# A streaming encoder step on eight cores: products and turns issued between panel products in the gated MLP, and five low halves of weight panels computed on GpSimd

## The chip, the cores and the metric

The kernel runs on the 8 cores of one Trainium2 chip as one program. Each core has a TensorE (PE in the rows; PEld is its weight load), a VectorE (DVE), a ScalarE (ACT), a GpSimd (POOL) and a SyncE (SP), whose queue issues the loads. The time is device microseconds of the slowest core. All times in the text count from the start of the profiled core's span. The core in the profile is core 0 unless a group of rows says otherwise.

## The reference

One step of a two-layer encoder trunk. Layer 0 is FFN, even mixer (forgetting attention and RWKV-7), FFN. Layer 1 is FFN, gated MLP, FFN. All residual branches are normalised before and after. The change lies in the second layer, and in the passages between the stages:

```python
def rms_norm(x, g):
    y = xf * lax.rsqrt(jnp.mean(xf * xf, axis=-1, keepdims=True) + RMS_EPS)
    return y * g
def macaron_half(x, g_pre, g_post, w_in, w_out):
    return x + 0.5 * rms_norm(swiglu(rms_norm(x, g_pre), w_in, w_out), g_post)
def odd_mixer(h, w_in, ln_g, ln_b, w_s, b_s, w_out, is_prompt):
    u, v = jnp.split(jax.nn.gelu(h @ w_in, approximate=False), 2, axis=-1)
    v = layer_norm(v, ln_g, ln_b)
    wm = jnp.where(cpos[None, :] <= cpos[:, None], w_s, 0.0)     # 128 x 128, 8 groups
    sp = jnp.einsum('gts,bnsgc->bntgc', wm, vg) + b_s            # spatial products
    return (u * sp) @ w_out, v
# x = x + rms_norm(odd_mixer(rms_norm(x, g2)), g3), then the next macaron_half
```

D_MODEL and the gated width are 1024, D_FF is 2816, everything is fp32.

## The kernel before

**Data.** Each core owns one tile of 128 tokens from the even mixer's output on. A weight comes from HBM in panels of 128 x 2048 fp32 (1 MB). To keep fp32 accuracy a panel is split: `hi` is the panel rounded to fp32r, by ScalarE (`act_split`, line 459), and `lo` is panel minus `hi`, by VectorE (`dve_split`, line 473, names `w_lo<-raw,w_hi`; `act_memory` and `x` in the place of `raw` are other raw slots). A panel is four blocks of 512 columns. Each block takes three products on TensorE (`three`, line 497): high by high, high by low, low by high. Where an activation's low half comes late, `low_last` (lines 507 and 510) puts the four products that need it behind the other eight of a panel, which need both halves of the panel itself.

**Stages.** After even_in (13 panels, a part of the mixer) come even_out (4 panels), ffn1 and ffn2 (33 each), gm_in (8), gm_out (4) and ffn3 (33). gm_in and gm_out are the gated MLP. The panels go round 6 raw slots (`raw_slot`) and 5 pairs of `hi` and `lo` (`hi_slot`). SP issues the loads in order, and waits for each until the low half of the panel that had its slot is done (`sp_panels`, line 432). `EARLY` are two panels of even_in whose low halves GpSimd computes (line 465).

**Order.** It is written out by hand, engine by engine, with a semaphore for each hand-over. Inside `act_…` and `dve_…` functions, `upto(i)` issues all splits up to panel i that have not been issued, so the place of an `upto` call sets where a split stands among the engine's other work. TensorE's functions wait for `lo_ready(pe, i)` before panel i.

**A passage** stands between two stages; the four here are even_out to ffn1, ffn1 to ffn2, ffn2 to gm_in and gm_out to ffn3. At its end TensorE turns x times the next gain (`pe_turn_x`, line 748, name `xn`; x times gain is `dve_next_x`, line 729), the last panels' products follow, then 7 warm-up products (line 515), and then the products of the halves with a diagonal of scales (`pe_turn_halves`, line 762), which opens the next stage. For these VectorE needs the root of the mean square: ScalarE squares the second half (`act_post_half`, line 681) and takes the root (line 688), VectorE inverts it (line 697) and multiplies it into the identity (`dve_scales`, line 743, `scales<-ident,stat`). Three panels of the next stage are split ahead of that (`AHEAD_SPLITS = 3`): on ScalarE ahead of the second squares, on VectorE ahead of the inverse. Later in the passage VectorE adds the branch to x (line 719, two SBUF tensors), ScalarE squares the new x and GpSimd takes the root of that (`pool_pre_root`, lines 630 and 632).

**The gated MLP.** `pe_gmlp` has four products of two panels each, q = 0 and 1 for v, 2 and 3 for u (h is the panel of a pair). v is normalised by VectorE (line 2614). Behind q = 2 come the spatial products (line 2520) and the spread of a gain, then q = 3. VectorE multiplies u by spatial plus bias in eight groups (`gated`, line 2590), TensorE turns the first four (`turn(0)`) behind q = 3, ScalarE copies the turned half (`turned`, line 2555) and VectorE takes its low half (line 2595). Then come gm_out's four panels, panels 0 and 1 for the first half, 2 and 3 for the second; `before(m)` puts other work ahead of panel m.

Of the kernel before, what the change touches and what calls it, by code (L numbers as in the profile page):

```python
# [26 lines left out]
F32 = mybir.dt.float32  # L27
F32R = mybir.dt.float32r
ALU = mybir.AluOpType
# [192 lines left out]
def program(nc, io, ctx):  # L222
# [178 lines left out]

    EARLY = (FIRST["even_in"], FIRST["even_in"] + 1)

    def hi_slot(i):
# [4 lines left out]
    def lo_ready(eng, i):  # L409
        if i in EARLY:  # L410
            eng.wait_ge(s_plo, EARLY.index(i) + 1)
        else:
            eng.wait_ge(s_lo, i + 1 - sum(n < i for n in EARLY))

# [45 lines left out]

    def pool_even_lo(pool):
        for i in EARLY:
            slot = hi_slot(i)
            pool.wait_ge(s_hi, i + 1)
            pool.tensor_tensor(lo[slot][:, :], raw_slots[raw_slot(i)], hi[slot][:, :].bitcast(F32),
                               ALU.subtract).then_inc(s_plo, 1)

    def dve_split(dve, i):
        if i in EARLY:
            return  # L470
        slot = hi_slot(i)
        dve.wait_ge(s_hi, i + 1)
        dve.tensor_tensor(lo[slot][:, :], raw_slots[raw_slot(i)], hi[slot][:, :].bitcast(F32),  # L473
                          ALU.subtract).then_inc(s_lo, 1)
# [1807 lines left out]

    def pe_mixer_out(pe, stage, left, order, parts=range(4), low_ready=None, before=None):

        for m, n, half in order:
# [8 lines left out]
            for b in parts:  # L2294
                k = 4 * half + b
                mm = three(pe, ps[:, 4 + n, :], left(k), [a[:, b, :] for a in blocks(i)], k == 0, k == KD - 1)
            if parts[-1] == 3:
                mm.then_inc(s_mm, 1)
# [189 lines left out]
    def pe_gmlp(pe):  # L2488
# [3 lines left out]
        def turned(h):  # L2492
            return 2 * 2 + h + 1

        for q in range(4):
            for h in range(2):
# [8 lines left out]
                for b in range(4):  # L2505
                    k = 4 * h + b
                    mm = three(pe, ps[:, GM_BANK[q], :], [a[:, k, :] for a in (m_hi, m_lo)],
                               [a[:, b, :] for a in blocks(i)], k == 0, k == KD - 1)
                mm.then_inc(s_mm, 1)
            if q == 0:  # L2510
                pe_spread(pe, LN_B_ROW, 6)
            elif q == 1:
                pe.wait_ge(s_xup, TT + 3)
                pe_spread(pe, LN_G_ROW, 4)
            elif q == 2:
                pe.wait_ge(s_vb, 1)
                pe.wait_ge(s_gm, 16 * 2)
                pe.wait_ge(s_wm, 1)
                for g in range(KD):
                    mm = pe.matmul(ps[:, 4 + g // 4, g % 4 * P:(g % 4 + 1) * P], ws_t[:, g, :], v[:, g * P:(g + 1) * P],  # L2520
                                   start=True, stop=True)
                mm.then_inc(s_sp, 1)
                pe_spread(pe, gain_row(3, POST_GAIN), 0)

        def turn(half):
            pe.wait_ge(s_gated, 4 * half + 4)
            for g in range(4 * half, 4 * half + 4):
                mm = pe.transpose(ps[:, 6 + g // 4, g % 4 * P:(g % 4 + 1) * P], u[:, g * P:(g + 1) * P], ident[:, :])
            mm.then_inc(s_gtr, 1)

        def before(m):
# [4 lines left out]
            elif m == 2:  # L2536
                pe.wait_ge(s_ghi, 2)
            elif m == 3:
                pe_spread(pe, gain_row(3, PRE_GAIN), 6)
                pe_turn_x(pe, 3)  # L2540

        turn(0)
# [3 lines left out]
        pe_mixer_out(pe, "gm_out", left, ((2, 0, 1), (3, 1, 1)), low_ready=lambda e: e.wait_ge(s_glo, 2), before=before)  # L2546

    def act_gmlp(act, upto):
# [38 lines left out]
    def dve_gmlp(dve, upto):  # L2587
# [82 lines left out]
    def _(pool):  # L2670
# [8 lines left out]
        pool.memset(g_post[0:1, 0:P], 1.0).then_inc(s_const, 1)  # L2679
        pool_even_lo(pool)  # L2680
# [39 lines left out]
    def _(pe):  # L2720
# [6 lines left out]
        for t in range(2):  # L2727
# [6 lines left out]
        pe_mixer_out(pe, "even_out", mixed, ((2, 0, 1), (3, 1, 1)), low_ready=lambda e: e.wait_ge(s_rwd, len(V)),  # L2734
                     before=lambda m: pe_turn_x(pe, 0) if m == 3 else None)
        pe_turn_halves(pe, 0)
# [152 lines left out]
```

## Time and the profile before

| | |
|---|---|
| median of 3 runs, us | 1063.89 (1061.73 to 1064.56) |
| the profiled execution, us | 1061.9 |
| its span, core 0 (the slowest), us | 1060.0 |
| the other cores' spans, us | 1052.1 to 1057.7 |
| busy share of core 0: TensorE, VectorE, ScalarE, GpSimd | 95%, 56%, 48%, 8% |
| bytes moved by DMA, mean rate | 182.16 MB, 172 GB/s |

The profiled execution is one run with the profiler; between its span and its time lie 1.9 us. A timeline row gives the start, the duration, the engine with line and operation, out <- in with partitions x elements, and in brackets how long the engine stood idle just before and what ended that. Rows of one kind that follow one another are merged with their count. fp32 products of `ident`, `scales` and the spatial weights show as two matmul records each.

### The profile page before, as it was taken

To read this page: it belongs to the slowest core of one execution; us is meant where nothing else is said; L and a number is where in the kernel's file an instruction comes from. 1 tells how busy PE (TensorE), PEld (TensorE's weight loads), DVE (VectorE), ACT (ScalarE), POOL (GpSimd) and SP (SyncE) were. 2 spreads that over 40 slices of the span, in tenths; PEclk is the share of its full clock that TensorE was granted. 3 is DMA by queue.
4 is the path that set the end of the run, shared out by engine and by line. 5 is a ranking of instruction groups with operands and counts; after the bars stand their busy time and mean duration, and the time that the engine had idled before them with its cause. 6 is when DMAs were issued, how large, how long until landed. Compare 5 with 4: busy or idle time off the path is not lost.

```text
span 1060.0 us, 17363 instructions; the slowest of 8 cores (1052.1 to 1060.0 us)
## 1 busy us (share of the span) xinstructions
PE 1005.0 (95%) x7522; PEld 820.9 (77%) x7522; DVE 596.3 (56%) x652; ACT 509.3 (48%) x584; POOL 86.1 (8%) x99
## 2 busy tenths in 40 slices
PE   6999999999999989999998888999999999979997
PEld 5888888888888779778786766788777878767875
DVE  4333232323212274735356652689888888768885
ACT  5332222323121343553255433567776777666774
POOL 0000000000000130130131322010001000101000
PEclk9999999999999989999999898899999999999999
DMA  7323223232322234212224102869999999958993
GB/s 218 119 80 121 98 82 117 80 119 80 105 94 87 112 109 144 81 42 80 82 82 141 42 3 82 281 235 327 342 345 328 333 343 345 326 175 292 330 339 135
DMA packets 28091, 182.16 MB, mean 172 GB/s; under 512 B 4151, under 2 KB 4935, under 8 KB 6894
## 3 DMA queue, kind: packets, MB, share of 16 engines
q1 hardware_dynamic: 28014, 181.04, 49.8%
q8 instruction: 60, 0.98, 0.4%
q14 instruction: 17, 0.14, 0.0%
HBM read 179.17 MB, written 1.86 MB: 171 GB/s over the span
## 4 chain that ended last, share of the span: by engine, by line
PE 78%; DVE 8%; DMA 5%; ACT 5%; issue 3%; POOL 1%; SPq 0%; DVEq 0%; ACTq 0%; POOLq 0%
PE ps L497 64%; DVE w_lo L473 4%; DMA raw<-in_panels 4%; ACT w_hi L459 2%; PE ps L1758 1%; DMA act_memory<-in_panels 1%; PE ps L507 1%; PE ps L1740 1%; PE ps L1749 1%; PE ps L762 1%; PE ps L2321 1%; PE ps L510 1%; PE ps L1767 0%; PE ps L1341 0%; PE ps L638 0%
## 5 line engine op out<-in xcount | busy, mean ns | idle before, releaser
L473 DVE TENSOR_TENSOR w_lo<-raw,w_hi 128x2048 fp32r<-128x2048 f32 x85 | 194.2, 2289 | 128.4 <-ACT w_hi L459 128.4
L459 ACT ACTIVATE w_hi<-raw 128x2048 fp32r<-128x2048 f32 x86 | 164.0, 1913 | 191.8 <-PE ps L497 188.5
L497 PE MATMUL ps<-act_hi,w_hi 128*128 128x512 f32 (+2 forms) x504 | 190.3, 378 | 4.5 <-DVE act_lo L652 4.5
L497 PE MATMUL ps<-act_lo,w_hi 128*128 128x512 f32 (+2 forms) x504 | 188.2, 373 | 0.0
L497 PE MATMUL ps<-act_hi,w_lo 128*128 128x512 f32 (+2 forms) x504 | 188.1, 373 | 0.0
L473 DVE TENSOR_TENSOR w_lo<-act_memory,w_hi 128x2048 fp32r<-128x2048 f32 x56 | 126.9, 2288 | 18.6 <-ACT w_hi L459 18.6
L497 PEld LDWEIGHTS ps<-act_hi,w_hi 128*128 128x128 f32 x504 | 96.9, 192 | 21.8 <-issue 5.6
L497 PE MATMUL ps<-w_hi,m_hi 128*128 128x512 f32 x272 | 110.5, 406 | 1.6 <-DVE w_lo L473 1.4
L497 PEld LDWEIGHTS ps<-act_lo,w_hi 128*128 128x128 f32 x504 | 96.9, 192 | 16.7 <-issue 0.7
L497 PEld LDWEIGHTS ps<-act_hi,w_lo 128*128 128x128 f32 x504 | 96.7, 192 | 16.4
L459 ACT ACTIVATE w_hi<-act_memory 128x2048 fp32r<-128x2048 f32 x56 | 105.9, 1914 | 4.0 <-DMA act_memory<-in_panels 3.9
L497 PE MATMUL ps<-w_hi,m_lo 128*128 128x512 f32 x272 | 107.6, 395 | 0.0
L497 PE MATMUL ps<-w_lo,m_hi 128*128 128x512 f32 x272 | 107.4, 395 | 0.0
L912 DVE TENSOR_TENSOR silu_hid<-silu_hid,ps 128x512 f32<-128x512 f32 x22 | 15.1, 688 | 130.3 <-PE ps L497 130.3
L497 PE MATMUL ps<-w_hi,hid_hi 128*128 128x512 f32 x176 | 68.8, 391 | 1.6 <-DVE w_lo L473 1.6
L497 PE MATMUL ps<-w_hi,hid_lo 128*128 128x512 f32 x176 | 68.5, 389 | 0.0
L497 PE MATMUL ps<-w_lo,hid_hi 128*128 128x512 f32 x176 | 68.5, 389 | 0.0
L497 PEld LDWEIGHTS ps<-w_hi,m_hi 128*128 128x128 f32 x272 | 51.5, 189 | 13.6 <-DVE w_lo L473 2.2
L497 PEld LDWEIGHTS ps<-w_hi,m_lo 128*128 128x128 f32 x272 | 51.5, 189 | 11.9
L497 PEld LDWEIGHTS ps<-w_lo,m_hi 128*128 128x128 f32 x272 | 51.7, 190 | 10.4
L497 PE MATMUL ps<-w_hi,ht_hi 128*128 128x512 f32 x132 | 53.5, 406 | 1.0 <-DVE w_lo L473 1.0
L497 PE MATMUL ps<-w_hi,ht_lo 128*128 128x512 f32 x132 | 52.0, 394 | 0.0
(347 smaller groups left out, 1490.1 us busy)
## 6 DMA issues: line engine op xcount, KB each, us to landing
raw<-in_panels SPq DMA_DIRECT2D x87, 1024.0 KB, 6.3
act_memory<-in_panels SPq DMA_DIRECT2D x56, 1024.0 KB, 10.8
x<-in_panels SPq DMA_DIRECT2D x18, 1024.0 KB, 11.3
x<-in_x SPq DMA_DIRECT2D x4, 512.0 KB, 8.5
k_cache<-in_k_cache SPq DMA_DIRECT2D x2, 1024.0 KB, 5.9
v_cache<-in_v_cache SPq DMA_DIRECT2D x2, 1024.0 KB, 8.4
consts<-in_consts SPq DMA_DIRECT2D x1, 928.0 KB, 7.2
g_post<-in_norm_g SPq DMA_DIRECT2D x1, 512.0 KB, 12.8
```

Source lines behind the costliest of these rows:

```text
L459: act.activation(hi[slot][:, :], raw_slots[raw_slot(i)], ACT.Copy).then_inc(s_hi, 1)
L473: dve.tensor_tensor(lo[slot][:, :], raw_slots[raw_slot(i)], hi[slot][:, :].bitcast(F32), ALU.subtract).then_inc(s_lo, 1)
L497: mm = pe.matmul(out, left[a], right[b], start=(first and n == 0), stop=(last and n == 2))
L507: pe.matmul(out, left(b)[0], right(b)[n], start=(first and b == n == 0), stop=False)
L510: mm = pe.matmul(out, left(b)[1], right(b)[0], start=False, stop=(last and b == 3))
L762: mm = pe.matmul(ps[:, 6 + half, k * P:(k + 1) * P], yp[:, at:at + P], scales[:, :], start=False, stop=True, skip_group_check=True)
L912: dve.tensor_tensor(hid[:, j % 2, :], silu[:, j % 2, :], ps[:, j % 2 * 4 + 2, :], ALU.mult).then_inc(s_hid, 1)
L1740: mm = pe.matmul(ps[part(c), h, part(j)], lt[rows, part(hh)], t_inv[rows, part(hh)], start=True, stop=True)
L1749: mm = pe.matmul(ps[part(other(h, c)), 1 + h, 2 * P + 32 * j:2 * P + 32 * j + 32], q_inv[part(c), part(hh)], level_half(y1[part(c), part(h ...
L1758: mm = pe.matmul(ps[part(c), 3, 32 * hh:32 * hh + 32], y1[part(c), part(hh)], level_half(q_inv[part(c), part(hh)], lv, Q_SIDE), start=True ...
L2321: mm = pe.transpose(ps[:, 2 + B % 2, c * P:(c + 1) * P], hid1[:, B % 2, c * P:(c + 1) * P], ident[:, :])
```

## The change

Three edits go together.

*Five more low halves on GpSimd.* `POOL_LO` extends `EARLY` by the third panel of ffn1, ffn2, gm_in and ffn3, which is the last of the three that are split ahead in each passage, and by panel 1 of gm_out. VectorE skips them, and who needs them waits on GpSimd's semaphore. GpSimd issues each ahead of the root of its passage, the one of gm_out behind the root for v.

*The gated MLP's order.* The spatial products and the gain's spread move from behind q = 2 to behind the first panel of q = 3, `turn(0)` from behind q = 3 to between the third and the last block of q = 3's second panel. ScalarE splits gm_out's panels 0 and 1 ahead of the gain's copy, copies the first turned half ahead of the GELU of the last product, and loads the square root's table later. VectorE takes the low half of the first turned half ahead of the last four gated groups, and gm_out's panel 3 ahead of x times gain.

*The turn of x* of two passages (even_out to ffn1, gm_out to ffn3) moves from ahead of the stage's last panel into it, behind its second block.

```diff
+    POOL_LO = EARLY + (FIRST["ffn1"] + 2, FIRST["ffn2"] + 2, FIRST["gm_in"] + 2, FIRST["gm_out"] + 1, FIRST["ffn3"] + 2,)
...
     def lo_ready(eng, i):
-        if i in EARLY:
-            eng.wait_ge(s_plo, EARLY.index(i) + 1)
+        if i in POOL_LO:
+            eng.wait_ge(s_plo, POOL_LO.index(i) + 1)
...
+    def pool_split(pool, i):
+        slot = hi_slot(i)
+        pool.wait_ge(s_hi, i + 1)
+        pool.tensor_tensor(lo[slot][:, :], raw_slots[raw_slot(i)], hi[slot][:, :].bitcast(F32),
+                           ALU.subtract).then_inc(s_plo, 1)
...
     def dve_split(dve, i):
-        if i in EARLY:
+        if i in POOL_LO:
             return
...
+        def spatial():
+            pe.wait_ge(s_vb, 1)
...
+            mm.then_inc(s_sp, 1)
+            pe_spread(pe, gain_row(3, POST_GAIN), 0)
...
+                    if (q, h, b) == (3, 1, 2):
+                        turn(0)
                 mm.then_inc(s_mm, 1)
+                if (q, h) == (3, 0):
+                    spatial()
...
-                pe_turn_x(pe, 3)
+        def within(m, b):
+            if (m, b) == (3, 1):
                 pe_turn_x(pe, 3)
...
         gelu(u[:, 0:512], 2, s_u)
+        upto(G0 + 9)
         act_spread(act, 3, POST_GAIN)
-        upto(G0 + 8)
+        turned(0)
         gelu(u[:, 512:1024], 3, s_u)
-        turned(0)
-        table(act, SQRT)
-        upto(G0 + 9)
+        upto(G0 + 10)
         turned(1)
         act_spread(act, 3, PRODUCT_GAIN)
+        table(act, SQRT)
...
         upto(G0 + 8)
+        turned(0)
         dve.wait_ge(s_u, 2)
         for g in range(4, KD):
             gated(g)
-        turned(0)
-        upto(G0 + 9)
+        upto(G0 + 10)
         turned(1)
-        upto(G0 + 10)
+        upto(G0 + 11)
         dve_next_x(dve, 3)
...
         for o in range(OUTS - 1):
+            pool_split(pool, FIRST[("ffn1", "ffn2", "gm_in", "ffn3")[o]] + 2)
             pool_pre_root(pool, o)
             if o == 2:
                 pool_gm_root(pool)
+                pool_split(pool, FIRST["gm_out"] + 1)
```

GpSimd's program from the end of the mixer on, as a difference (+ is the changed kernel; L630 and L632 are the two parts of a passage's root, the line of the clearing of `ws_t` and of v's root shifts by the edit):

```order
-L2580 MEMSET ws_t 64x8x64
+L2589 MEMSET ws_t 64x8x64
+L465 TENSOR_TENSOR w_lo1<-act_memory,w_hi1 128x2048
 L630 TENSOR_TENSOR stat<-stat,eps 128x1
 L632 TENSOR_TENSOR stat<-stat,eps 128x1
+L465 TENSOR_TENSOR w_lo4<-raw1,w_hi4 128x2048
 L630 TENSOR_TENSOR stat<-stat,eps 128x1
 L632 TENSOR_TENSOR stat<-stat,eps 128x1
+L465 TENSOR_TENSOR w_lo2<-act_memory,w_hi2 128x2048
```

One split now stands ahead of each passage's root; behind these rows come v's root, two more splits in a row (panel 1 of gm_out, third of ffn3) and the last root.

ScalarE from the squares of v on, before (L2551 is the GELU, L582 a gain's copy, L2555 the copy of a turned half, L459 a panel's high half: w_hi2 is the last panel of gm_in, w_hi3, w_hi4, w_hi0 and w_hi1 are panels 0 to 3 of gm_out):

```order
L2551 ACTIVATE u<-ps,stat 128x512
L582 ACTIVATE g_post<-ps 128x1024
L459 ACTIVATE w_hi3<-act_memory 128x2048
L2551 ACTIVATE u<-ps,stat 128x512
L2555 ACTIVATE m_hi<-ps 128x512
L440 ACT_TABLE_LOAD
L459 ACTIVATE w_hi4<-act_memory 128x2048
L2555 ACTIVATE m_hi<-ps 128x512
L582 ACTIVATE g_pre<-ps 128x1024
L459 ACTIVATE w_hi0<-x 128x2048
L459 ACTIVATE w_hi1<-raw1 128x2048
```

The same stretch of ScalarE in the changed kernel, where the lines are shifted by one or nine:

```order
L2560 ACTIVATE u<-ps,stat 128x512
L460 ACTIVATE w_hi3<-act_memory 128x2048
L460 ACTIVATE w_hi4<-act_memory 128x2048
L582 ACTIVATE g_post<-ps 128x1024
L2564 ACTIVATE m_hi<-ps 128x512
L2560 ACTIVATE u<-ps,stat 128x512
L460 ACTIVATE w_hi0<-x 128x2048
L2564 ACTIVATE m_hi<-ps 128x512
L582 ACTIVATE g_pre<-ps 128x1024
L441 ACT_TABLE_LOAD
L460 ACTIVATE w_hi1<-raw1 128x2048
```

Panels 0 and 1 of gm_out moved ahead of the gain's copy, the first turned half ahead of the second GELU, and the table behind the second gain's copy.

VectorE from gm_out's last splits to the scales of the passage to ffn3, before (L729 is x times gain, L737 products times gains, w_lo1 is panel 3 of gm_out, w_lo2 to w_lo4 the first three panels of ffn3):

```order
L729 TENSOR_TENSOR xn<-x,ps 128x1024
L473 TENSOR_TENSOR w_lo1<-raw1,w_hi1 128x2048
L692 TENSOR_SCALAR stat<-stat 128x1
L737 TENSOR_TENSOR xn<-ps,g_pre 128x512
L473 TENSOR_TENSOR w_lo2<-raw0,w_hi2 128x2048
L473 TENSOR_TENSOR w_lo3<-act_memory,w_hi3 128x2048
L473 TENSOR_TENSOR w_lo4<-act_memory,w_hi4 128x2048
L697 RECIPROCAL stat<-stat 128x1
L743 TENSOR_SCALAR scales<-ident,stat 128x128
```

The same stretch of VectorE in the changed kernel:

```order
L473 TENSOR_TENSOR w_lo1<-raw1,w_hi1 128x2048
L729 TENSOR_TENSOR xn<-x,ps 128x1024
L692 TENSOR_SCALAR stat<-stat 128x1
L737 TENSOR_TENSOR xn<-ps,g_pre 128x512
L473 TENSOR_TENSOR w_lo2<-raw0,w_hi2 128x2048
L473 TENSOR_TENSOR w_lo3<-act_memory,w_hi3 128x2048
L697 RECIPROCAL stat<-stat 128x1
L743 TENSOR_SCALAR scales<-ident,stat 128x128
```

The split of panel 3 moved ahead of x times gain, and the third split of ffn3 left this engine.

## Rows read from the trace of the kernel before

**Rows 1.** The page, busy time: engine, us, share of the span, instructions

```profile
PE 1005.0 (95%) x7522; PEld 820.9 (77%) x7522; DVE 596.3 (56%) x652; ACT 509.3 (48%) x584; POOL 86.1 (8%) x99
```

**Rows 2.** TensorE's waits, 660 to 1060 us: releaser, total, times, longest

```profile
PE ps L762 <- DVE scales L743: 4.7, 3, 3.0
PE ps L748 <- DVE xn L729: 1.7, 2, 1.3
```

**Rows 3.** Timeline of TensorE, gated MLP: start, us, instruction, idle before

```profile
920.84 2.05 PE L2520 MATMUL ps<-v,ws_t 128*128 128x128 f32 x16 [1.29 <-DVE v L2614]
930.53 0.50 PE L507 MATMUL ps<-w_hi,m_hi 128*128 128x512 f32 x1 [0.83 <-ACT m_hi L2555]
936.08 0.51 PE L497 MATMUL ps<-w_hi,m_hi 128*128 128x512 f32 x1 [1.41 <-DVE w_lo L473]
940.53 0.39 PE L507 MATMUL ps<-w_hi,m_hi 128*128 128x512 f32 x1
950.55 1.72 PE L515 MATMUL ps<-ident 128*128 128x128 f32 x14
```

**Rows 4.** Timeline of TensorE, the first products of the halves of each passage

```profile
693.35 2.05 PE L762 MATMUL ps<-scales,xn 128*128 128x128 f32 x16
796.87 2.05 PE L762 MATMUL ps<-scales,xn 128*128 128x128 f32 x16 [1.49 <-DVE scales L743]
899.05 2.05 PE L762 MATMUL ps<-scales,xn 128*128 128x128 f32 x16 [0.21 <-DVE scales L743]
955.32 2.05 PE L762 MATMUL ps<-scales,xn 128*128 128x128 f32 x16 [3.04 <-DVE scales L743]
```

**Rows 5.** Stretches: PE, PEld, DVE, ACT, POOL busy, PEclk, DMA share, GB/s

```profile
700.00:705.00 5.00, 5.00 (x23) 4.08 (x22) 4.10 (x2) 1.27 (x4) 3.41 (x2) 1.00 0.16 28
840.00:880.00 40.00, 40.00 (x175) 31.11 (x174) 35.04 (x26) 31.64 (x26) 0.00 (x0) 1.00 1.00 344
935.00:940.00 5.00, 3.92 (x10) 3.09 (x11) 3.92 (x3) 4.32 (x3) 0.00 (x0) 0.67 0.44 152
950.00:960.00 10.00, 6.96 (x46) 6.11 (x45) 8.38 (x10) 5.45 (x8) 0.00 (x0) 1.00 0.99 336
```

**Rows 6.** Timeline of GpSimd, 362 to 382 us

```profile
363.18 4.92 POOL L465 TENSOR_TENSOR w_lo<-raw,w_hi 128x2048 fp32r<-128x2048 f32 x1 [361.43 <-ACT w_hi L459]
375.08 5.04 POOL L465 TENSOR_TENSOR early_lo<-raw,early_hi 128x2048 fp32r<-128x2048 f32 x1 [6.98 <-ACT early_hi L459]
```

**Rows 7.** Timeline of VectorE, 361 to 382 us

```profile
361.33 2.29 DVE L473 TENSOR_TENSOR w_lo<-raw,w_hi 128x2048 fp32r<-128x2048 f32 x1 [7.85 <-ACT w_hi L459]
374.34 1.28 DVE L710 SCALAR_TENSOR_TENSOR x<-silu_hid,stat,x 128x1024 f32<-128x1024 f32 x1
377.37 3.83 DVE L624 SCALAR_TENSOR_TENSOR xn<-x,stat,g_pre 128x1024 f32<-128x1024 f32 x1
```

**Rows 8.** VectorE by line and form: busy us, mean ns, idle before

```profile
L743 DVE TENSOR_SCALAR scales<-ident,stat 128x128 f32<-128x128 f32 x4 | 1.1, 286 | 0.1
```

**Rows 9.** Line 1369 alone: durations ns min/median/max, first and last start

```profile
L1369 DVE TENSOR_SCALAR prob<-prob,rsum x8: 475/486/1583, 566.6 to 619.1; 128x512 f32<-128x512 f32 x8
```

**Rows 10.** Timelines of VectorE and of GpSimd, 602.9 to 604 us

```profile
603.00 1.58 DVE L1369 TENSOR_SCALAR prob<-prob,rsum 128x512 f32<-128x512 f32 x1
603.04 1.27 POOL L1681 TENSOR_TENSOR xn<-r_own,t 128x512 f32<-128x512 f32 x1 [4.75 <-DVE t L1543]
```

**Rows 11.** Timeline of ScalarE, high half of the third next panel, three passages

```profile
687.46 1.92 ACT L459 ACTIVATE w_hi<-act_memory 128x2048 fp32r<-128x2048 f32 x1
792.17 1.92 ACT L459 ACTIVATE w_hi<-raw 128x2048 fp32r<-128x2048 f32 x1 [1.17 <-DMA raw<-in_panels]
894.36 1.92 ACT L459 ACTIVATE w_hi<-act_memory 128x2048 fp32r<-128x2048 f32 x1 [0.86 <-DMA act_memory<-in_panels]
```

**Rows 12.** Timeline of GpSimd, 680 to 700 us

```profile
689.38 0.52 POOL L2580 MEMSET ws_t<- 64x512 f32 x1 [42.21 <-DMA bs<-in_bs]
```

**Rows 13.** A stretch of core 2, columns as in Rows 5

```profile
950.00:960.00 10.00, 8.45 (x38) 7.38 (x39) 7.55 (x11) 6.43 (x7) 0.15 (x1) 0.83 0.97 340
```

More of the change, by code:

```diff
@@ L409, in lo_ready @@
     def lo_ready(eng, i):
-        if i in EARLY:
-            eng.wait_ge(s_plo, EARLY.index(i) + 1)
+        if i in POOL_LO:
+            eng.wait_ge(s_plo, POOL_LO.index(i) + 1)
         else:
-            eng.wait_ge(s_lo, i + 1 - sum(n < i for n in EARLY))
+            eng.wait_ge(s_lo, i + 1 - sum(n < i for n in POOL_LO))
     def last_user(i, slot):
@@ L459, in act_split @@
         act.activation(hi[slot][:, :], raw_slots[raw_slot(i)], ACT.Copy).then_inc(s_hi, 1)
[L461 to L466, printed above, removed]
+    def pool_split(pool, i):
[3 more added lines that the diff above has]
+                           ALU.subtract).then_inc(s_plo, 1)
     def dve_split(dve, i):
-        if i in EARLY:
+        if i in POOL_LO:
             return
@@ L2279, in sp_states, with pe_mixer_out @@
         store(sp, io["state_b"], state[0][:, :])
-    def pe_mixer_out(pe, stage, left, order, parts=range(4), low_ready=None, before=None):
+    def pe_mixer_out(pe, stage, left, order, parts=range(4), low_ready=None, before=None, within=None):
         for m, n, half in order:
@@ L2296, in pe_mixer_out @@
                 mm = three(pe, ps[:, 4 + n, :], left(k), [a[:, b, :] for a in blocks(i)], k == 0, k == KD - 1)
+                if within:
+                    within(m, b)
             if parts[-1] == 3:
@@ L2493, in turned, with turn @@
             return 2 * 2 + h + 1
+        def spatial():
+            pe.wait_ge(s_vb, 1)
+            pe.wait_ge(s_gm, 16 * 2)
+            pe.wait_ge(s_wm, 1)
+            for g in range(KD):
+                mm = pe.matmul(ps[:, 4 + g // 4, g % 4 * P:(g % 4 + 1) * P], ws_t[:, g, :], v[:, g * P:(g + 1) * P],
+                               start=True, stop=True)
+            mm.then_inc(s_sp, 1)
+            pe_spread(pe, gain_row(3, POST_GAIN), 0)
+        def turn(half):
+            pe.wait_ge(s_gated, 4 * half + 4)
+            for g in range(4 * half, 4 * half + 4):
+                mm = pe.transpose(ps[:, 6 + g // 4, g % 4 * P:(g % 4 + 1) * P], u[:, g * P:(g + 1) * P], ident[:, :])
+            mm.then_inc(s_gtr, 1)
         for q in range(4):
@@ L2514, in pe_gmlp @@
                 pe_spread(pe, LN_G_ROW, 4)
[L2515 to L2529, printed above, removed]
         def before(m):
@@ L2539, in before @@
                 pe_spread(pe, gain_row(3, PRE_GAIN), 6)
+        def within(m, b):
+            if (m, b) == (3, 1):
                 pe_turn_x(pe, 3)
-        turn(0)
         pe.wait_ge(s_ghi, 1)
@@ L2545, in pe_gmlp @@
         pe_mixer_out(pe, "gm_out", left, ((0, 0, 0), (1, 1, 0)), low_ready=lambda e: e.wait_ge(s_glo, 1), before=before)
-        pe_mixer_out(pe, "gm_out", left, ((2, 0, 1), (3, 1, 1)), low_ready=lambda e: e.wait_ge(s_glo, 2), before=before)
+        pe_mixer_out(pe, "gm_out", left, ((2, 0, 1), (3, 1, 1)), low_ready=lambda e: e.wait_ge(s_glo, 2), before=before,
+                     within=within)
     def act_gmlp(act, upto):
@@ L2679, in _ @@
         pool.memset(g_post[0:1, 0:P], 1.0).then_inc(s_const, 1)
-        pool_even_lo(pool)
+        for i in EARLY:
+            pool_split(pool, i)
         pool_mixer(pool)
@@ L2734, in _ @@
         pe_mixer_out(pe, "even_out", mixed, ((2, 0, 1), (3, 1, 1)), low_ready=lambda e: e.wait_ge(s_rwd, len(V)),
-                     before=lambda m: pe_turn_x(pe, 0) if m == 3 else None)
+                     within=lambda m, b: pe_turn_x(pe, 0) if (m, b) == (3, 1) else None)
         pe_turn_halves(pe, 0)
```

## The prediction

> **What bounds the kernel now.** The page comes first: TensorE is busy 95% of the span [rows 1], so behind 660 us, where the change lies, time can be won only where TensorE stands still or runs slowly. The list of waits gives these places [rows 2]: 4.7 us for the scales that open a passage, 1.7 us for x times gain; 1.29 us for v before the spatial products, 0.83 for the first turned half and 1.41 for a low half stand in matmul rows [rows 3]. The four passages differ: the products of the halves start at 693.35, 796.87 (after 1.49 of waiting), 899.05 (0.21) and 955.32 (3.04) [rows 4]. Third, the clock: in 935 to 940 it was granted at 0.67, part of the time at 1.2 instead of 2.4 GHz, right behind the two waits of the first two gm_out panels [rows 5]; the twelve products of panel 1 took from 936.08 to 940.53, 4.45 us [rows 3], where twelve at full clock take 2.75 (in 840 to 880, at a clock of 1.00, 175 products filled 40 us: 0.23 each [rows 5]). Fourth, the DMA: it stands at a share of 0.16 in 700 to 705 and of 1.00 in the second FFN [rows 5], and near it from 715 on, so in the FFNs a panel's landing moves only if the start of that stretch moves.
>
> **What the change does to the path.** Two things: the order in the gated MLP, and who computes five low halves.
>
> *The price of a low half on GpSimd.* Two of this shape stand in the trace: 4.92 and 5.04 us [rows 6]. The first began while a VectorE split ran until 363.62, the second while a product of two SBUF tensors ran until 375.62 [rows 7]; both ended 4.5 us after those. So a GpSimd split costs 4.5 us, and starts only when VectorE's two-input instruction is done. The reverse holds as well: a two-input instruction of 128 x 1024, 1.28 us at 374.34, was issued at 377.37 behind the second split and took 3.83, to 381.20, 1.1 us after the split ended [rows 7]. So VectorE stands until the split is over and then runs nearly its whole length. All five new splits are of this form.
>
> *Which VectorE instructions stand behind them.* Panel splits, surely: same form as both. The scales (line 743, SBUF to SBUF, one tensor and a pointer scalar) decide the passages. They take 286 ns for 128 columns [rows 8]; the same kind (line 1369, 512 columns) takes 475 at its shortest [rows 9]. That is 0.49 ns a column against 1.12 for a split (2.29 us for 2048) [rows 7]: both run in a mode of double rate. And the one of line 1369 that was issued at 603.00 took 1.58 us, beside a GpSimd instruction from 603.04 to 604.31 [rows 10]. So I take the scales to wait for a running split to its end, plus about 0.1. The bound below is that they slip past: then they cost nothing (first rival).
>
> The Trainium skill speaks against this change here: "SBUF — State Buffer", section on the two separate sides, says that VectorE and GpSimd share one port pair as an exclusive lock, held for the whole instruction, against VectorE instructions in a 2-port mode or with two SBUF inputs. "VectorE: DVE Perf Modes", section on the perf-mode tier table, puts fp32 tensor_scalar from SBUF at 2x. By that rule the scales are locked out and the sum is the one below; by rows of the two-input form alone it would be that of the first rival. The trace's 1.58 us agrees with the rule.
>
> *The passages.* Each new split of a passage (third panel of the next stage) is released by its high half, which ScalarE computes before the second squares, and so before the scales. TensorE's products can then start no earlier than the end of that high half + 0.1 + 4.5 + 0.15.
> - even_out to ffn1: high half done 689.38 [rows 11], but GpSimd clears ws_t until 689.90 [rows 12]: 694.6 instead of 693.35, **+1.25**. The turn of x between blocks of panel 3 saves a wait of about 0.4 (1.7 less 1.3) ahead of this; the split hides that.
> - ffn1 to ffn2: 794.09 + 4.7 = 798.8 instead of 796.87, **+1.95**. VectorE loses its last split there, which would have saved 1.3 of the 1.49; the lock takes it. Everything before is 1.25 later, high half too: its DMA chain began behind the first passage.
> - ffn2 to gm_in: alone 896.28 + 4.7 = 901.0 instead of 899.05. But TensorE now comes 3.2 late, at 902.25, while the saturated DMA, and so the high half, is only 1.25 late: 902.25 too. **0** more, 3.2 in all. If the high half were late as TensorE is, it would be +1.95.
>
> The slot of raw panels that a split frees comes free 2 to 3 us later, and SP issues in order, so the next load and all behind it stand; in the second and third passage five loads are outstanding, in the first the DMA share falls to 0.16 anyway: 0, and at most the same 2 to 3 us if the queue ran dry.
>
> *The gated MLP* (times of before). Spatial products behind the first half of the fourth product: the third product ends at 919.55 and v is there at 920.84 [rows 3]; TensorE now comes at 922.2, so the 1.29 wait goes. Spatial ends 924.2, the first four gated products 925.4, the turn at 926.9, the block left over 928.2. ScalarE, with gm_out's panels 0 and 1 ahead of the gain copy, has their high halves at 922.0 and 923.9 (0.6 for the GELU behind 919.55, then 1.8 to 1.9 a piece). So GpSimd takes panel 1's low half from 924.0 to 928.5, and VectorE's low half of panel 0, ready to start at 925.4, is locked until then and done at 930.55. Panel 0 starts at 930.6: before, 930.53 [rows 3]. The whole gain up to here is turned into this wait of 2.4. Then it pays: panel 1's low half lies ready, no wait of 1.41 and no slow clock: behind the turn and a gain spread (1.2) it starts at 934.55 and ends at 937.3, not 940.53, **-3.2**. Panel 2 ends at 940.05. The low half of panel 3, now ahead of x times gain on VectorE, is done at 941.25 (ScalarE: turned half 934.65, gain copy 935.75, table 937.05, high half 938.95; VectorE 2.29); two blocks, the turn of x at 942.7 without the 1.3 wait [rows 2], two blocks: 946.05, where the warm-up products behind panel 3 began at 950.55 [rows 3]. That is **-1.3** more, -4.5 together. The table load stands in ScalarE's slack no longer; its 1.28 delays that high half, and TensorE waits 0.5 of it.
>
> *gm_out to ffn3.* ScalarE's three high halves end at 946.45, VectorE's second low half at 947.45; GpSimd waits for that, then holds until 951.95; scales, products at 952.1. Before: 955.32. Of the -4.5 a further **+1.3** is lost; TensorE stands 4.3 us instead of 3.04 [rows 4]. Free of the lock it would start at 947.95.
>
> **The sum.** 1.25 + 1.95 + 0 - 4.5 + 1.3 = 0.0. To this comes the clock. TensorE will wait 1.7, 3.4, 2.4 and 4.3 us at four places. A panel at the lower level costs 1.7 (4.45 - 2.75). After 3.04 us on this core the clock stayed at 1.00 [rows 5]; on core 2 the stretch 950 to 960 shows 0.83 [rows 13]. Bounds 0 and four times 1.7; I take about one, **+1.6**, as one core of these two shows it. The profiled execution took 1061.9 (span 1060.0), 2.0 under the median of the three runs, 1063.89; the profile's 1063.5 becomes **1065.5** there.
>
> **The rivals.** A measurement of this kernel tells about 0.3% (3.2 us) from no change.
> 1. *The scales slip past the split.* For it: no row shows line 743 itself beside GpSimd. Against it: line 1369. Then the first passage gives -0.4, the second -1.3, the third nothing more (its DMA holds it), the gated MLP -4.5 and the last passage 947.95, -2.8 more: -9.0, 1055. Chance 0.20.
> 2. *The clock falls behind each long wait.* Place: the first products behind the waits of 3.4, 2.4 and 4.3 us. For it: 0.67 in 935 to 940 after waits of only 0.83 and 1.41 [rows 3, 5]. Against it: 1.00 after 3.04. Three times 1.7 is 5.1: 1069.0. It decides from two such stretches on (0 + 3.4, over the 3.2 above). Chance 0.20.
> 3. *The change does not reorder where it says*: VectorE's low half of panel 0 starts ahead of GpSimd's. It needs the spatial products to end 1.4 earlier than I place them. Then panel 0 starts at 928.3, GpSimd's split ends 932.2, just in time, and the last passage starts at 950.4: -1.7, 1063.8 with the clock's 1.6. Chance 0.10.
> My forecast: 0.50, with its own range of 1062 to 1069 (clock 0 to 1.7 twice, third passage up to +1.95, GpSimd at 4.5 to 5.0).
>
> **The numbers.** The range 1057 to 1070 leaves out most of rival 1 (0.18) and a tail above (0.03). Faster than 1060.7: rival 1, and 0.02 of the rest, 0.22. Slower than 1067.1: 0.17 of rival 2, 0.13 of the others, 0.30. Same 0.48.
>
> **What would show it.** Scales of about 2 us or more in the second and fourth passage (286 ns now), ending with GpSimd's splits; a split of panel 0 in gm_out of some 5 us; panel 1 of gm_out with no wait; a wait ahead of the products of 3.4 us in the second and 4.3 in the fourth passage. Scales of 286 ns beside a running split would make the forecast wrong towards 1055; granted clocks near 0.6 behind those waits, towards 1069.

## The result: slower, 1072.25 us against 1063.33

Over four runs each on one chip the changed kernel took 1072.25 us (1069.21 to 1074.10), the kernel before 1063.33; the ratio is 1.0069, 95% interval 1.0046 to 1.0092. That is outside the predicted range, and on the slower side. (On some chips one half of the cores gets less clock in some runs; ratios here leave such runs out, and where too few were left there is none.)

The profiled execution took 1074.1 us; its slowest core is core 7, the source of the rows below unless said otherwise. Against [rows 1] TensorE's busy time grew too, although its instructions are the same 7522:

```profile
PE 1012.7 (94%) x7522; PEld 828.3 (77%) x7522; DVE 600.0 (56%) x647; ACT 509.1 (47%) x584; POOL 109.4 (10%) x104
```

Since two cores differ by some us in the mixer ahead of the change, I compare ways inside a core: from the first product of the halves of one passage to that of the next, medians over eight cores (us). "To the first passage" starts at the spread of the gains (line 564).

| | before | changed | difference |
|---|---|---|---|
| to the first passage | 12.2 | 13.2 | +1.0 |
| first to second (ffn1) | 102.1 | 105.4 | +3.3 |
| second to third (ffn2) | 102.2 | 105.5 | +3.3 |
| third to fourth (gated MLP) | 56.1 | 56.2 | +0.1 |
| fourth to the end (ffn3) | 105.4 | 107.2 | +1.8 |

The sum, 9.5, is about the loss of 8.9. The first line hides a spread: by core it is -1.4 to +2.7. Four views tell where it sits. TensorE's waits from 660 us on (releaser, total, times, longest), to be read against [rows 2]:

```profile
PE ps L762 <- DVE scales L743: 12.1, 4, 4.3
PE ps L507 <- DVE w_lo L473: 2.6, 1, 2.6
PE ps L497 <- DVE w_lo L473: 1.2, 2, 1.0
```

The x times gain wait is gone; that for the scales grew from 4.7 on core 0 (3.0 on core 7) to 12.1, in all four passages. The scales themselves (by line and form, as [rows 8]) take eleven times as long:

```profile
L743 DVE TENSOR_SCALAR scales<-ident,stat 128x128 f32<-128x128 f32 x4 | 12.5, 3115 | 0.4 <-DVE stat L697 0.3
```

Timelines of ScalarE, GpSimd and VectorE in the third passage (ScalarE's row answers to the last of [rows 11], GpSimd's to [rows 6]):

```profile
902.16 1.92 ACT L460 ACTIVATE w_hi<-act_memory 128x2048 fp32r<-128x2048 f32 x1 [0.95 <-PE ps L497]
```

```profile
904.16 4.53 POOL L465 TENSOR_TENSOR w_lo<-act_memory,w_hi 128x2048 fp32r<-128x2048 f32 x1 [88.47 <-ACT w_hi L460]
```

```profile
906.01 0.17 DVE L697 RECIPROCAL stat<-stat 128x1 f32<-128x1 f32 x1 [2.47 <-ACT stat L688]
906.44 2.32 DVE L743 TENSOR_SCALAR scales<-ident,stat 128x128 f32<-128x128 f32 x1 [0.27 <-DVE stat L697]
908.68 0.68 DVE L737 TENSOR_TENSOR xn<-ps,g_pre 128x512 f32<-128x512 f32 x1
```

The split ends at 908.69, the scales at 908.76. In the second and third passage the products start 6.63 to 6.69 us behind the start of the third high half, on all eight cores. The first products of the halves, timeline of TensorE, against [rows 4]:

```profile
697.46 2.05 PE L762 MATMUL ps<-scales,xn 128*128 128x128 f32 x16 [2.15 <-DVE scales L743]
802.91 3.68 PE L762 MATMUL ps<-scales,xn 128*128 128x128 f32 x16 [3.39 <-DVE scales L743]
908.82 3.64 PE L762 MATMUL ps<-scales,xn 128*128 128x128 f32 x16 [2.33 <-DVE scales L743]
965.08 3.78 PE L762 MATMUL ps<-scales,xn 128*128 128x128 f32 x16 [4.26 <-DVE scales L743]
```

The second thing to see is the duration: 3.6 to 3.8 instead of 2.05 in three of the four. Behind the wait the sixteen products run at the low clock, and the panel behind them begins there too. Stretches (columns as in [rows 5]):

```profile
840.00:880.00 40.00, 40.00 (x181) 31.96 (x180) 34.59 (x27) 30.50 (x28) 0.00 (x0) 1.00 0.99 337
910.00:915.00 5.00, 5.00 (x25) 4.50 (x24) 2.46 (x4) 3.10 (x4) 0.00 (x0) 0.78 1.02 393
965.00:970.00 5.00, 4.92 (x20) 4.63 (x21) 1.79 (x4) 1.70 (x3) 0.00 (x0) 0.50 0.86 338
```

0.50 is 1.2 GHz throughout. By the start of the next instruction these products took over 2 us in 22 of the 32 passages (8 cores x 4), in the kernel before in 4.

The gated MLP, timeline of TensorE from gm_out's panel 0 on, beside [rows 3]; then VectorE and GpSimd:

```profile
942.09 0.47 PE L507 MATMUL ps<-w_hi,m_hi 128*128 128x512 f32 x1 [2.64 <-DVE w_lo L473]
943.23 0.63 PE L507 MATMUL ps<-w_hi,m_hi 128*128 128x512 f32 x1
946.50 0.60 PE L2510 MATMUL ps<-ident,u 128*128 128x128 f32 x4
947.67 0.50 PE L497 MATMUL ps<-w_hi,m_hi 128*128 128x512 f32 x1
950.34 0.39 PE L497 MATMUL ps<-w_hi,m_lo 128*128 128x512 f32 x1
```

```profile
935.42 1.13 DVE L2599 SCALAR_TENSOR_TENSOR u<-ps,bs,u 128x128 f32<-128x128 f32 x4 [1.08 <-PE ps L2502]
936.46 5.48 DVE L473 TENSOR_TENSOR w_lo<-act_memory,w_hi 128x2048 fp32r<-128x2048 f32 x1
```

```profile
935.21 4.58 POOL L465 TENSOR_TENSOR w_lo<-act_memory,w_hi 128x2048 fp32r<-128x2048 f32 x1 [4.39 <-ACT w_hi L460]
```

Panel 0's low half takes 5.48, panel 0 waits 2.64 and then runs 4.41 us (942.09 to 946.50), at the low clock from its fourth product on; panel 1 starts without a wait at full clock. The low clock moved from panel 1 to panel 0.

### The profile page after: what moved, and what is told of

Its sections match the earlier page's. It is cut to its first block, busy times and chain, and to the rows that moved or that the text cites. A ratio compares the mean times of both kernels' runs of the same rounds, so it can differ in the third digit from the quotient of the medians.

```text
span 1072.3 us, 17363 instructions; the slowest of 8 cores (1057.9 to 1072.3 us)
## 1 busy us (share of the span) xinstructions
PE 1012.7 (94%) x7522; PEld 828.3 (77%) x7522; DVE 600.0 (56%) x647; ACT 509.1 (47%) x584; POOL 109.4 (10%) x104
## 3 DMA queue, kind: packets, MB, share of 16 engines
q1 hardware_dynamic: 28014, 181.04, 48.9%
## 4 chain that ended last, share of the span: by engine, by line
PE 82%; DVE 7%; ACT 4%; DMA 4%; issue 3%; SPq 0%; ACTq 0%; DVEq 0%
PE ps L497 65%; DVE w_lo L473 2%; DMA raw<-in_panels 2%; PE ps L507 2%; PE ps L1758 2%; ACT w_hi L460 1%; PE ps L762 1%; DMA x<-in_panels 1%; DVE scales L743 1%; PE ps L1740 1%; PE ps L510 1%; PE ps L1749 1%; PE ps L2323 1%; PE ps L564 1%; PE ps L1375 1%
## 5 line engine op out<-in xcount | busy, mean ns | idle before, releaser
L473 DVE TENSOR_TENSOR w_lo<-raw,w_hi 128x2048 fp32r<-128x2048 f32 x84 | 191.8, 2289 | 131.3 <-ACT w_hi L460 131.3
L473 DVE TENSOR_TENSOR w_lo<-act_memory,w_hi 128x2048 fp32r<-128x2048 f32 x52 | 121.0, 2349 | 14.0 <-ACT w_hi L460 14.0
L465 POOL TENSOR_TENSOR w_lo<-raw,w_hi 128x2048 fp32r<-128x2048 f32 x2 | 9.4, 4708 | 450.6 <-ACT w_hi L460 450.6
```

## The experiments

Two theories. **Lock and clock**: VectorE's scales stand behind GpSimd's split; the wait costs itself and then a stretch at 1.2 GHz. **Rivals**: the new order costs by itself; raw slots that come free late, or GpSimd's traffic, cost; the clock falls for another reason. Four groups ran, each on a chip of its own, with the kernel before as the measure. The chips grant the FFNs different clocks (0.81 to 0.84 in the trace of locks_only in the first group, 1.00 on most cores of the third and fourth), which matters below. The kernel before is shared in a group, its median stands once. Medians are of all runs, ratios are not.

| group, kernel | ratio to before, 95% interval | median; before, us |
|---|---|---|
| 1 order_only | 0.9942 (0.9925 to 0.9959) | 1088.55, 1094.67 |
| 1 locks_only | 1.0044 (1.0028 to 1.0061) | 1099.85 |
| 1 scales_on_scalar | 0.9956 (0.9936 to 0.9977) | 1088.88 |
| 1 warm | 1.0030 (1.0013 to 1.0047) | 1097.95 |
| 2 changed_again | 1.0021 (0.9993 to 1.0048) | 1082.35, 1080.57 |
| 2 behind_scales | none | 1074.43 |
| 2 scales_again | none | 1073.07 |
| 2 best | 0.9925 (0.9899 to 0.9951) | 1072.14 |
| 3 changed_third | 1.0057 (1.0009 to 1.0106) | 1082.62, 1070.66 |
| 3 warm_again | 0.9986 (0.9958 to 1.0014) | 1067.38 |
| 3 not_third | 1.0034 (0.9994 to 1.0073) | 1074.83 |
| 3 order_again | 0.9925 (0.9887 to 0.9962) | 1061.41 |
| 4 lone_third | 1.0090 (1.0059 to 1.0122) | 1075.92, 1064.37 |
| 4 locks_again | 1.0122 (1.0083 to 1.0161) | 1080.86 |
| 4 order_third | 0.9940 (0.9909 to 0.9970) | 1057.70 |
| 4 best_again | 0.9885 (0.9865 to 0.9906) | 1052.04 |

**The order alone (order_only, order_again, order_third).**

```diff
-    POOL_LO = EARLY + (FIRST["ffn1"] + 2, ...)
+    POOL_LO = EARLY
...
-            pool_split(pool, FIRST[("ffn1", "ffn2", "gm_in", "ffn3")[o]] + 2)
...
-                pool_split(pool, FIRST["gm_out"] + 1)
```

> The changed kernel with the five low halves back on VectorE: only the new order of the gated MLP and the two turns of x are left. Theory (lock and clock: the loss comes from the scales waiting for GpSimd's splits, and from the low clock behind these waits): scales at 0.29 us again, no passage above its time before, the low half of gm_out's panel 0 in 2.3 us instead of 5.5, and the last passage 5 to 7 us earlier against the third: 1057 us (1055 to 1060), against 1063.3 for the kernel before and 1072.3 for the changed one. Rival 1 (the new order itself costs, since the spatial products and the turn break up panels): 1064 or more. Rival 2 (the raw slots that come free later are what costs): as the theory here, since the slots come free early again.

> Only the new order of the gated MLP and the two turns of x, all five low halves on VectorE, beside the changed kernel on one chip. Theory (lock and clock carry the whole loss; the order itself gains 4.5 us and more): 50 to 51 us from the third passage's products to the fourth's against 56.3 in the kernel before and 54.7 to 56.3 in the changed one; 0.5 to 0.7% faster than the kernel before, 0.8 to 1.3% faster than the changed one at full clock. Rival 1 (the order gains little by itself): 52.5 us or more.

> Only the new order and the turns of x, all five low halves on VectorE, as the yardstick of the best version: 48.8 us from the third passage's products to the fourth's at full clock, with a wait of 2.5 for the scales in the fourth passage; 0.5 to 0.9% faster than the kernel before.

Faster by 0.6 to 0.75% on three chips; with the full clock the way from the third to the fourth passage is 48.85 us. The rival that the order costs falls. First products of the third and the fourth passage in order_again, core 0:

```profile
891.83 2.05 PE L762 MATMUL ps<-scales,xn 128*128 128x128 f32 x16
940.67 2.05 PE L762 MATMUL ps<-scales,xn 128*128 128x128 f32 x16 [2.46 <-DVE scales L743]
```

Against the changed kernel on the same chip (54.8, median of the cores) the 5.95 are the wait for panel 0's low half (2.65), its low clock (1.5) and 1.8 more for the scales (4.26 less 2.46).

**The locks alone (locks_only, locks_again)**: the kernel before, with GpSimd's passage splits.

```diff
+    POOL_LO = EARLY + (FIRST["ffn1"] + 2, FIRST["ffn2"] + 2, FIRST["gm_in"] + 2, FIRST["ffn3"] + 2)
...
+            pool_split(pool, FIRST[("ffn1", "ffn2", "gm_in", "ffn3")[o]] + 2)
             pool_pre_root(pool, o)
```

> The kernel before with nothing new but the four passage splits on GpSimd. Theory (lock and clock): each passage's products start 4.7 us behind the end of the third high half; +1 in the first, about +3 in the second and third, +2 in the fourth, whose VectorE split now stands behind GpSimd's too, and +2 for the low clock behind it: 1074 us (1071 to 1077). Rival 1 (the new order costs): 1064 to 1068, less than the changed kernel.

> The kernel before with the four passage splits on GpSimd, beside the others on one chip. Theory: at full clock waits of 1 to 3 us in the first three passages and 4 to 5.2 in the fourth; 0.8 to 1.4% slower than the kernel before. At a grant of 0.85 to 0.95 in the FFNs, 0.4 to 0.8% slower. Rival 1 (the new order costs): no more than 0.3% slower.

On the first chip only 0.4%: the FFNs were granted 0.81 to 0.84, the third high half came early against TensorE, and passages two and three waited 0 to 0.3 us. My 1074 there missed this. On the fourth chip the ratio is 1.0122, but not all of that is waiting: in two of the four executions behind it a pair of cores was granted only 0.95 (in the profiled one, cores 2 and 3 took 114.8 us from the second to the third passage), and the other two took 1072.33 us, 0.75% above the kernel before. Core 0 of locks_again, at full clock:

```profile
793.64 2.05 PE L762 MATMUL ps<-scales,xn 128*128 128x128 f32 x16 [2.15 <-DVE scales L743]
896.58 2.05 PE L762 MATMUL ps<-scales,xn 128*128 128x128 f32 x16 [0.99 <-DVE scales L743]
954.53 3.79 PE L762 MATMUL ps<-scales,xn 128*128 128x128 f32 x16 [3.98 <-DVE scales L743]
```

**The scales off the lock (scales_on_scalar, scales_again) and the split off the scales (behind_scales)**, both on the changed kernel; ScalarE's copy replaces VectorE's line 743 in the first two.

```diff
         act_post_root(act, i)
         if o < OUTS - 1:
+            act.wait_ge(s_prc, i + 1)
+            if o:
+                act.wait_ge(s_btr, 2 * o)
+            act.activation(scales[:, :], ident[:, :], ACT.Copy, scale=stat[:, 7, i:i + 1]).then_inc(s_dg, 1)
...
-            dve_scales(dve, o)
```

```diff
+            pool.wait_ge(s_dg, o + 1)
             pool_split(pool, FIRST[("ffn1", "ffn2", "gm_in", "ffn3")[o]] + 2)
```

> The changed kernel itself, unaltered, on the chip of this group, as the yardstick of the three others. On the first chip it was 0.7% slower than the kernel before; there the clock in the two FFNs was granted at 1.00. If the FFNs are granted about 0.85, as on the second chip, the panels take longer than the loads, the third high half comes early against TensorE and the waits of the second and third passage shrink: then 0.0 to 0.4% slower; at 1.00 again 0.5 to 0.9% slower.

> The changed kernel with one edit: ScalarE computes the scales (a copy of the identity with the inverse root as its scale, between the root and the table load) instead of VectorE; all five splits stay on GpSimd. Theory (lock on the scales, clock): the passages no longer wait for the splits; the products start within 0.5 us of the warm-up's end in the first three passages, the products of the halves take 1.94 us there instead of 3.4, and the last passage opens 4 to 5 us earlier; the wait of 2.6 for panel 0's low half stays: 1058 us (1055 to 1062). Rival 2 (the slots that come free late, or GpSimd's traffic beside everything else): 1068 to 1072, the splits being as they are.

> The changed kernel with the scales computed by ScalarE, on the chip of this group. Theory (lock): 0.6 to 1.2% faster than the changed kernel, products of the halves at 2.0 us in every passage. Rival 2: no more than 0.3% faster.

> The changed kernel with one edit: GpSimd waits for the scales before each of the four passage splits. Theory (lock): the scales take 0.29 us again and no passage waits for a split; the splits now run behind the scales and hold up VectorE's two-input instructions there instead, of which none is on TensorE's path; the low half is ready 4.7 us behind the scales, before its panel at 7.6: 0.6 to 1.2% faster than the changed kernel. Rival 2 (late slots are the cost; they come free still later here): as slow as the changed kernel or slower.

By medians of all runs 9.3 (scales_again) and 7.9 us ahead of the changed kernel on the chip of group 2, with the same five splits on GpSimd; on its cores 4 to 7, which kept more of their clock, the way from third to fourth passage is 49.3 to 52.3 us against 53.2 to 54.8. So neither its traffic nor late slots cost, but the order of the split and the scales. TensorE's waits, core 5, of scales_again and then of behind_scales:

```profile
PE ps L507 <- DVE w_lo L473: 2.6, 1, 2.6
PE ps L762 <- ACT scales L2445: 1.0, 4, 0.4
```

```profile
PE ps L507 <- DVE w_lo L473: 2.6, 1, 2.6
PE ps L762 <- DVE scales L743: 0.6, 2, 0.3
```

The wait for panel 0's low half stays in both, as expected: that lock was not touched.

**The clock by itself (warm, warm_again)**: the changed kernel, TensorE working through the wait.

```diff
-        pe_keep_warm(pe, 1)
+        pe_keep_warm(pe, 17 if o == 3 else 9)
         pe.wait_ge(s_dg, o + 1)
```

> The changed kernel with more warm-up products ahead of the scales' wait: 15 instead of 7 in the first three passages, 23 instead of 7 in the fourth, so that TensorE works through most of the wait. The lock and the start of the products stay as they are. Theory (lock and clock; about two thirds of the loss are products at the low clock): the products of the halves take 1.94 us in every passage and the loss behind them goes, 1.5 to 2 us in each of three to four passages of a core: 1066 us (1064 to 1068). Rival 3 (the lock's waits alone make up the loss, the clock falls for another reason): 1071 to 1074.

> The changed kernel itself, as the yardstick of this group. Where the FFNs are granted the full clock: 0.5 to 0.9% slower than the kernel before, waits of 2 us and more in the second and third passage; where they are granted less: 0.0 to 0.4% slower, waits of 0.2 to 1.1 there.

> The changed kernel with 15 warm-up products instead of 7 in the first three passages and 23 in the fourth, beside the changed kernel on one chip. Theory (the clock is its own part of the loss): the products of the halves at 1.94 us and the first two panels at 5.6 in every passage where the changed kernel has 2.4 to 3.4 and 6.0 to 6.9; per core one to four passages at 1.5 us each: 0.15 to 0.5% faster than the changed kernel where the waits are 2 us and more, the same within 0.2% where they are 1 us. Against it (the extra products run past the scales where the wait is short, 8 of them being 2 us): up to 0.2% slower where the waits are 0.2 to 1.1.

On the first chip it told little: the changed kernel didn't run beside it, and in passages two and three the added products ran past the scales (no wait left). On the third the changed kernel is at 1.0057 and this one at 0.9986, 0.7% apart, more than the 0.5 that I gave, though the two intervals just touch. Part of this is the clock of whole cores: in three of the seven executions behind changed_third's ratio a pair of cores was granted 0.94 to 0.96, mean over the span, in none of warm_again's eight. The other four took 1068.5 to 1071.4 us, 0.3% above the 1067.0 that is the median of those eight. The scales of core 5 take 3.1 us on average, 3.0 in changed_third. Core 5 of changed_third, then of warm_again:

```profile
905.80 3.36 PE L762 MATMUL ps<-scales,xn 128*128 128x128 f32 x16 [2.47 <-DVE scales L743]
962.10 3.78 PE L762 MATMUL ps<-scales,xn 128*128 128x128 f32 x16 [4.27 <-DVE scales L743]
```

```profile
904.76 2.05 PE L762 MATMUL ps<-scales,xn 128*128 128x128 f32 x16 [1.39 <-DVE scales L743]
959.57 2.05 PE L762 MATMUL ps<-scales,xn 128*128 128x128 f32 x16 [0.70 <-DVE scales L743]
```

All 32 passages of warm_again run these products in 1.8 to 1.95 us. The way from the fourth passage to the end is 104.9 on all eight cores, 106.4 to 107.5 in changed_third. So the low clock behind the waits is a part of the loss by itself: 2.1 us behind the fourth passage, where the products start no sooner behind the split. From the first to the second passage 0.5 came back, from the second to the third nothing (104.3 against 103.9, medians); on two cores the added products ran 0.7 us past the scales there.

**The third passage (not_third, lone_third).** The changed kernel without GpSimd's split of gm_in's third panel; and the kernel before with that split alone.

```diff
+    POOL_LO = EARLY + (FIRST["ffn1"] + 2, FIRST["ffn2"] + 2, FIRST["gm_out"] + 1, FIRST["ffn3"] + 2,)
...
+            if o != 2:
+                pool_split(pool, FIRST[("ffn1", "ffn2", "gm_in", "ffn3")[o]] + 2)
```

```diff
+    POOL_LO = EARLY + (FIRST["gm_in"] + 2,)
...
+            if o == 2:
+                pool_split(pool, FIRST["gm_in"] + 2)
```

> The changed kernel with the split of gm_in's third panel back on VectorE; the other four stay on GpSimd. Prediction's step (the loads of ffn2 are pinned, so that TensorE's lateness of the second passage is swallowed before the third): the way from the second passage's products to the third's is about as short as in the kernel before plus nothing, 102.2 at full clock, and the gain against the changed kernel is nothing in the third passage beyond its low clock. Theory now (the loads wait for slots that TensorE and the splits free, so the third high half comes as late as TensorE): with the split on VectorE the wait shrinks from 2.3 to about 0.2 and the products run at 1.94: the way is 102.5 to 103.7 at full clock against 105.5, 0.2 to 0.35% faster than the changed kernel.

> The kernel before with one split more on GpSimd, that of gm_in's third panel; nothing else is moved. Theory now (the third high half starts 2.1 to 4.0 us ahead of the warm-up wherever TensorE stands, and the products start 6.65 us behind its start): a wait of 0.9 to 2.8 us in the third passage, 1 to 2.8 more on the way from the second passage's products to the third's than the 102.1 of the kernel before, and up to 1.5 more behind it where the clock falls. Handed on from the second passage instead (the pinned loads): at full clock 0 to 0.3 us of waiting here, since nothing ahead of it is late. Either way within 0.4% of the kernel before in its time.

In not_third the second passage still waits (1.0 to 2.4 us), yet the third waits 0 on six of eight cores and the way is 102.0 to 104.0. In lone_third nothing ahead is late, and the third waits 2.1 to 3.1 with a way of 104.0 to 106.6. Core 1 of not_third, then of lone_third:

```profile
800.90 2.05 PE L762 MATMUL ps<-scales,xn 128*128 128x128 f32 x16 [1.85 <-DVE scales L743]
902.96 2.05 PE L762 MATMUL ps<-scales,xn 128*128 128x128 f32 x16
```

```profile
794.53 2.05 PE L762 MATMUL ps<-scales,xn 128*128 128x128 f32 x16
898.68 3.06 PE L762 MATMUL ps<-scales,xn 128*128 128x128 f32 x16 [2.16 <-DVE scales L743]
```

The price belongs to each passage's own split, wherever TensorE stands. The whole times do not tell not_third (1.0034) from changed_third (1.0057), as their intervals overlap; the ways do. lone_third's 0.9% is above the 0.4 that I allowed. In four of the six executions behind it one or two pairs of cores were granted 0.95 to 0.96; the other two, the profiled one among them, took 1067.5 and 1068.1 us, 0.3% above the kernel before, and the ways of the profiled one add up to 3 to 4 us. Whether the split has anything to do with the clock of these pairs is not shown.

**The best version (best, best_again)**: scales on ScalarE, and panel 1's split behind panel 0's low half.

```diff
+                lo_ready(pool, FIRST["gm_out"])
                 pool_split(pool, FIRST["gm_out"] + 1)
```

> As the one with the scales on ScalarE, and GpSimd's split of gm_out's panel 1 waits until VectorE has done that of panel 0. Theory (lock; also in the gated MLP it takes a low half that TensorE waits for): panel 0's split takes 2.3 us instead of 5.5 and the wait of 1.3 to 2.7 ahead of panel 0 goes, panel 1's is ready 2 us before its panel: 0.1 to 0.3% faster than with the scales on ScalarE alone, and 0.5 to 0.9% faster than the kernel before. Rival: panel 1 or panel 2 waits instead, no difference.

> Scales on ScalarE, and GpSimd's split of gm_out's panel 1 behind VectorE's of panel 0. Theory: 46.8 us from the third passage's products to the fourth's, waits of 0.2 in the first three passages and 0.45 in the fourth: 2 us in the gated MLP and its passage, and about 1.5 in the others, ahead of the one with all low halves on VectorE: 0.2 to 0.4% faster than that, and 0.9 to 1.2% faster than the kernel before at full clock.

1052.04 against 1064.37 and 1057.70 (order_third): faster than both kernels, and than the order without GpSimd. Timeline of TensorE, core 5 of best_again; 46.82 us from third to fourth passage, 102.2 to 102.3 in the FFNs:

```profile
898.74 2.05 PE L762 MATMUL ps<-scales,xn 128*128 128x128 f32 x16 [0.17 <-ACT scales L2445]
945.56 2.05 PE L762 MATMUL ps<-scales,xn 128*128 128x128 f32 x16 [0.42 <-ACT scales L2445]
```

## Why the prediction was wrong

**What held.** A split costs 4.5 us on GpSimd (4.50 to 4.63; 5.20 where it waits for VectorE's). The scales wait it out, as the rule on the shared port pair in the Trainium skill ("SBUF — State Buffer", section on the two separate sides) has it for an instruction in a two-port mode; the 2.3 to 4.2 us of line 743 agree. Rival 1 is out. "End of that high half + 0.1 + 4.5 + 0.15" held within 0.1 us in the second and third passage. Panel 0's low half "some 5 us" was 5.48, its wait 2.64 for 2.4, panel 1 waited for nothing, the fourth passage waited 4.26 for 4.3. Rival 3 didn't come.

That the first passage lost 1.0 for 1.25 is luck. GpSimd's clearing of ws_t, which the prediction placed by core 0 alone, held the split up by another time on each core: on core 5 until 685.30, 2.0 us behind the high half, with a wait of 4.09, and on core 4 so long that the scales had run before the split, in 0.28 us, and TensorE did not wait.

**First failed step: the third passage, "0 more".** I took the loads of ffn2 as pinned by a full DMA, so that the third high half would be 1.25 late and TensorE 3.2. The loads are not pinned: each waits for the low half that frees its slot, and behind a passage they stood. The prediction named this ("at most the same 2 to 3 us if the queue ran dry") and took 0. It ran dry. SyncE's waits in the second passage (786 to 822 us), then the DMA share 7 to 12 and 17 to 22 us behind that passage's first products (802.91) in the changed kernel, and in core 7 before 6 to 11 and 16 to 21 us behind them (794.46):

```profile
SPq L433 <- DVE w_lo L473: 30.8, 8, 9.9
SPq L433 <- POOL w_lo L465: 4.7, 1, 4.7
```

```profile
810.00:815.00 5.00, 5.00 (x24) 4.06 (x23) 4.89 (x4) 1.99 (x3) 2.80 (x2) 1.00 0.38 134
820.00:825.00 5.00, 5.00 (x24) 3.90 (x23) 5.00 (x5) 3.78 (x5) 0.00 (x0) 1.00 0.67 197
```

```profile
800.00:805.00 5.00, 5.00 (x24) 4.06 (x23) 4.97 (x3) 1.92 (x3) 2.88 (x2) 1.00 0.98 329
810.00:815.00 5.00, 5.00 (x25) 4.06 (x24) 5.00 (x5) 3.73 (x5) 0.00 (x0) 1.00 1.00 316
```

While TensorE stood, the loads under way landed, and the next had to wait for low halves of panels that come behind the passage. So the whole chain moves with TensorE: the third high half starts 1.5 to 3.8 us ahead of the warm-up in the second and third passage before, and 1.5 to 3.5 in the changed kernel. The third passage costs its own wait (2.28, mean over cores) and clock like the second, as not_third and lone_third show: +3.3 in place of 0. "If the high half were late as TensorE is, +1.95" was the right branch. For the second passage the +1.95 of core 0 was small for the median core, which had had no wait there.

**Second failed step: the clock, "I take about one, +1.6".** The products of the halves and the two panels behind them lost 0.7, 1.1, 1.1 and 1.4 us in the four passages (means over cores, against before): 4.3. Panel 0 of gm_out lost 1.2 more (4.1 us for 2.9, means; 1.1 to 1.5 on seven cores, nothing on core 4), which my -4.5 for the gated MLP had not: on core 2, where the third passage's products ran at full clock, the warm-up behind panel 3 came 48.6 us after them, where the prediction had 47.0 (946.05 less 899.05). Rival 2 named the mechanism, with a chance of 0.20, and its 1069.0 lacked the third passage. That 1069.0 and 3.3 make the measured time is in part luck: it put 1.7 on three places, where five lost 0.7 to 1.4 each (5.5). The Trainium skill ("TensorE: Matmul & The Clock Gate", Part 1 on the clock gate) sets the clock by how busy TensorE has been of late; warm_again agrees, since products in the same wait bring 2.05 back.

Put together: 4.3 for 1.6 and 3.3 less its 1.1 of clock for 0 are 4.9 of the 6.8 between 1065.5 and 1072.25; panel 0's clock is 1.2. This is an estimate, as it sets medians and means over cores against a sum worked out for core 0.

**The sign of the parts.** The order alone gains 7.2 us between the third and fourth passage (48.85 for 56.06, medians on two chips). The first rival had 48.9 there (947.95 less 899.05), but by another path: it kept the wait at panel 0 and had none for the scales, order_again has none at panel 0 and 2.46 for the scales. GpSimd's five low halves cost all that the order gains and three quarters as much again (1.0057 against 0.9925 on one chip).

## What to carry to other kernels

Work handed to GpSimd that reads two SBUF tensors must not stand in front of a short VectorE instruction on the path: give that instruction to another engine or issue the long one behind it; both made up for the loss here. Price a wait of TensorE with the low clock behind it. Before calling a transfer pinned, follow what frees its buffer: here it was the late engine itself.

## What the runs showed of the hardware

VectorE's instructions that read PSUM and one SBUF tensor ran beside GpSimd's split at their usual length (four gated groups, 1.13 us at 935.42, inside a split from 935.21 to 939.79; 1.11 with no split), and a reciprocal of 128 x 1 took 0.17. The split and the scales waited. All three of these read SBUF alone, so that is not by itself what tells the reciprocal from the other two. The waits in the second and third passage depended on the chip: in locks_only, with the FFNs granted 0.81 to 0.84, TensorE waited 0 to 0.3 us there, at full clock 1.0 to 3.2 (locks_again, six cores). The changed kernel's ratios, 1.0021 on the second chip and 1.0057 and 1.0069 on two others, point the same way, but their intervals overlap.
